# Latent attention on TensorE: transposes of two blocks back moved ahead of the present block's scores

## The chip, the cores and the metric

One core of a Trainium2 chip runs the kernel. The metric is device time in microseconds (us); lower is better. A measurement of this kernel is the median of several executions.

## What is computed

One decoder layer on 1024 prompt tokens and 8 new tokens. The part that the change touches is the causal latent attention over the prompt, 4 heads, swept in blocks of 128 queries:

```python
def block(i):
    qs, qr = query block i (latent part, rotary part)
    s = (qs @ ckv.T + qr @ krope.T) * MLA_SCALE
    s = where(key_pos <= qpos, s, -inf)
    p = softmax(s)
    return p @ ckv
```

Before it stand the input projection, decode attention and the gated linear attention; after it the output projection, LayerNorm and the MLP.

## The kernel before, in words

The program is written by hand for five engines, each with its own in-order stream of instructions; semaphores are the only link between them. The attention stage is `pe_mla` (L1690), `act_mla` (L1778) and `dve_mla` (L1809). Its unit of work is u = 8 h + i: head h (0 to 3), row block i (0 to 7), so 32 units. Unit u has i + 1 blocks of 128 keys. All three engines run a loop over v = 0, 1, ... in which step v treats several units at different depths. Matmuls are done in three passes of high and low parts.

On **TensorE**, step v is: `scores(v)` (L1691: 5 or 6 matmuls for up to 512 keys, 11 above, into two PSUM banks chosen by v % 2; from v = 2 it waits until the exponential of unit v - 2 is done); for v % 8 = 0 the head projections `pe_qk(v)`; `probabilities_T(v - 2)` (L1742: i + 1 transposes of the normalised rows of unit v - 2, four to a PSUM bank; it waits for the norm, semaphore `pn_done`, and for a free one of two transpose banks, `tp`, 4 and 5); for v = 6, 10, 14, ... `values(v - 3)` (L1720: four row blocks' product with V, after the last of them has been evacuated); else `pe_qk(v)` (L1656), which makes the next head's queries and keys: at steps 2 to 5 of head 0, 0 to 3 of heads 1 and 2, and not at all in head 3. After step 31 the first output-projection matmuls fill the places of the scores.

On **VectorE**, step v is: wait for `scores(v)`; row maximum (L1821) and bias (L1822); reciprocal and norm of unit v - 1 (L1826, L1828), which counts `pn_done`; at v = 6, 10, ... the evacuation of the values (L1814, `evacuate`); then the low part of the transposed probabilities of unit v - 2 (L1846), which frees the transpose bank; then low parts of head projections and weights.

```python
dve.wait_ge(sc_full, v + 1)
dlink(dve, dve.tensor_reduce(stat[:, v % 4, 0:1], sc_used(v), AX.XY, ALU.max))
dve.tensor_scalar(stat[:, v % 4, 1:2], ...).then_inc(nb_done, 1)
u = v - 1
...
dve.tensor_scalar(prow[:, u % 2, c], ...).then_inc(pn_done, 1)
```

On **ScalarE**, step v is: high part of the transposed probabilities of unit v - 2 (L1782), then the exponential of unit v (L1793); for v % 4 = 2 the exponential goes first, and the high part also waits for `values(v - 3)`. Head weights are split at v = 1, 6, 13 (L1558, L1562), and W_out's first tiles at v = 26, 28, 30 (L2042, L2047). SyncE loads the next head's weights and W_out tiles in this stage (`sp_mla`, L1855); POOL has nothing in it.

Of the kernel before, what the change touches and what calls it, by code (L numbers as in the profile page):

```python
# [75 lines left out]
def hymba_step(nc, a, out, scratch, zs, hvs, w2s):  # L76

    with ExitStack() as ctx:
# [1325 lines left out]
        def split(eng, name):  # L1404

            eng.wait_ge(ml_done, SPLITS.index(name) + 1)

        def passes(pe, o, pairs, stop=True, start=True):

            n = 3 * len(pairs)  # L1410
            for i, (w, x) in enumerate((w, x) for (wh, wl), (xh, xl) in pairs for w, x in ((wh, xh), (wh, xl), (wl, xh))):
                mm = pe.matmul(o, w, x, start=(start and i == 0), stop=(stop and i == n - 1))
            return mm
# [202 lines left out]
        UNITS = 8 * HEADS  # L1616
# [21 lines left out]
        def head_bank(h):  # L1638

            return wk if h else mb  # L1640

        def sc_view(u):

            i = u % 8
            w = max((i + 1) * P, 256)
            nb = 1 if w <= 512 else 2
            return psum[:, 2 * (u % 2):2 * (u % 2) + nb, 0:w // nb], nb, w // nb
# [5 lines left out]
        def blocks(u, g):  # L1653
            return range(4 * g, min(4 * g + 4, u % 8 + 1))

        def pe_qk(pe, v):  # L1656
            for kind, h, b in qk_tasks(v):
                key = (kind, h, b)
                pe.wait_ge(wh_lo, h + 1)
                wk.begin(pe, key)  # L1660
                if kind == "q":
                    wk.full(passes(pe, wk.of(key), [((wqh[:, k], wql[:, k]), (cqh[:, k, C2[b]], cql[:, k, C2[b]])) for k in range(3)]))
                else:
                    wk.full(passes(pe, wk.of(key), [((wqh[:, 3 + k], wql[:, 3 + k]), (ckh[:, k, C2[b]], ckl[:, k, C2[b]])) for k in range(2)]))
# [25 lines left out]
        def pe_mla(pe):  # L1690
            def scores(v):  # L1691
                h, i = v // 8, v % 8
                if i == 0:
                    bank = head_bank(h)
                    bank.read(pe, ("k", h, 1)), bank.read(pe, ("k", h, 0))
                    bank.read(pe, ("q", h, 1)), bank.read(pe, ("q", h, 0))
                    if h == 0:
                        gb.read(pe, ("gT", 7)), gb.read(pe, ("gTs",))
                        pe.wait_ge(masks_in, MASKS_IN)
                        split(pe, "kr")  # L1700
                        mb.read(pe, ("v", 2)), mb.read(pe, ("v", 3))
                    if h < 2:
                        pe.wait_ge(qs_stacked, QS_BASE + 32 * (h + 1))
                if v == 1:
                    mb.read(pe, ("v", 4)), mb.read(pe, ("v", 5))
                if v >= 2:
                    pe.wait_ge(ex_done, v - 1)
                s, nb, w = sc_view(v)
                qc = slice(i * P, (i + 1) * P)
                for p in range(nb):  # L1710
                    kc = slice(p * w, (p + 1) * w)
                    passes(pe, s[:, p, :], [((qh[h % 2][:, qc], ql[h % 2][:, qc]), (kn_hi[h][:, kc], kn_lo[h][:, kc]))], stop=False)
                    pe.matmul(s[:, p, :], qrs[:, HEAD[h], qc], krh[:, kc], start=False, stop=False)
                    if p == nb - 1:
                        d = 0 if i == 0 else w - P
                        pe.matmul(s[:, p, d:d + P], identr[:], causalr[:], start=False, stop=False)
                    mm = pe.matmul(s[:, p, :], qrs[:, HEAD[h], qc], krl[:, kc], start=False, stop=True)
                mm.then_inc(sc_full, 1)

            def values(u):  # L1720
                h, hf = u // 8, u % 8 // 4
                key = ("pv", h, hf)
                tp.read(pe, (u, len(range(1 + (u % 8 >= 4))) - 1))
                if hf:
                    tp.read(pe, (u, 0))
                wk.begin(pe, key)
                for j in range(4 * hf + 4):
                    q0 = max(0, j - 4 * hf) * P
                    for n, (vv, pp) in enumerate(((vh, pth), (vh, ptl), (vl, pth))):
                        mm = pe.matmul(wk.of(key)[:, q0:512], vv[:, j, HEAD[h] * P:(HEAD[h] + 1) * P], pp[:, j, q0:512],  # L1730
                                       start=(j == 0 and n == 0), stop=(j == 4 * hf + 3 and n == 2))
                wk.full(mm)

            def out_early(i, ms, u):

                pe.wait_ge(ex_done, u + 1)
                pe.wait_ge(mx_lo, i + 1)
                pe.wait_ge(wo_lo, i + 1)
                for m in ms:
                    out_matmul(pe, 0, m, i)  # L1740

            def probabilities_T(u):  # L1742
                pe.wait_ge(pn_done, u + 1)
                if u == 0:
                    mb.read(pe, ("v", 6)), mb.read(pe, ("v", 7))
                for g in range(1 + (u % 8 >= 4)):
                    tp.begin(pe, (u, g))
                    for j in blocks(u, g):
                        mm = pe.transpose(tp.of((u, g))[:, (j % 4) * P:(j % 4 + 1) * P], prow[:, u % 2, j * P:(j + 1) * P], ident)
                    tp.full(mm)  # L1750

            for v in range(UNITS + 3):
                if v < UNITS:
                    scores(v)
                if v == UNITS:
                    out_early(0, (0, 1), UNITS - 2)
                    out_early(1, (0, 1), UNITS - 2)
                if v == UNITS + 1:
                    out_early(0, (2, 3), UNITS - 1)
                if v == UNITS + 2:  # L1760
                    out_early(1, (2, 3), UNITS - 1)
                if v and v % 8 == 0:
                    pe_qk(pe, v)
                if 0 <= v - 2 < UNITS:
                    probabilities_T(v - 2)
                if v >= 3 and (v - 3) % 4 == 3:
                    values(v - 3)
                if v == 0 or v % 8:
                    pe_qk(pe, v)
# [225 lines left out]
        def out_matmul(pe, b, m, i):  # L1995
            mh, ml = mixs[b % 2] if b else mix_first
            k, w = K_ORDER[i], slice(m * P, (m + 1) * P)
            for n, (part, mx) in enumerate(((0, mh), (0, ml), (1, mh))):
                mm = pe.matmul(out_bank(KD * b + m), wohl[:, i, part, w], mx[:, k, :], start=(i == 0 and n == 0), stop=(i == KD - 1 and n == 2))
            return mm  # L2000
# [1203 lines left out]

        SP = [sp_project, sp_mla_in, sp_mla, sp_out, sp_hidden, sp_steps, sp_last]
        PE = [pe_project, pe_gla, pe_mla_in, pe_mla, pe_out, pe_hidden, pe_steps, pe_last]
        AC = [act_project, act_gla, act_mla_in, act_mla, act_out, act_hidden, act_steps, act_last]
        DV_ = [dve_project, dve_gla, dve_mla_in, dve_mla, dve_out, dve_hidden, dve_steps, dve_last]
# [124 lines left out]
```

## Time and profile before

| what | us |
|---|---|
| median of 3 runs | 1269.83 (1269.66 to 1270.19) |
| the profiled execution's own time | 1270.14 |
| its span, first to last instruction | 1268.5 |
| TensorE busy in the span | 1227.2 (97%) |
| VectorE / ScalarE busy | 822.4 (65%) / 561.6 (44%) |
| attention stage, some 373 to 505 of the span | 132 |

The time outside the span (1.6 us) is start and end of the program. Busy shares are averages over stages. A line of a timeline has the start, the duration, the engine, the line of the kernel, the operation and, in brackets, how long the engine stood idle before it and what released it. Matmuls overlap in their records (their ends are modelled), so the distance between two starts is the time that one takes on the path.

### The profile page before, as it was taken

The page shows a single profiled execution, that of the slowest core. Times are in us where ns is not written, and L with a number is a line of the kernel's source. Part 1 is how long each engine was busy: PE and PEld are TensorE (multiplying, and loading weights), DVE is VectorE, ACT ScalarE, POOL GpSimd, SP SyncE. Part 2 cuts the span into 40 slices and gives each one's busy share as a digit, 9 for nine tenths or more (in the row PEclk, how much of TensorE's full clock was granted, in tenths as well). Part 3 has the DMA queues.
Part 4 walks back from the last instruction along what each step waited for, and adds up shares of the span by engine and source line. Part 5 has one row for each costly group of instructions (what it writes and reads, how often), then busy time and mean ns, then how long its engine had stood idle before and what let it go on. Part 6 is the DMA issues. An engine that isn't in the chain of part 4 may idle for free. (4 is left out here: it accounts for less than half of the span.)

```text
span 1268.5 us, 24507 instructions
## 1 busy us (share of the span) xinstructions
PE 1227.2 (97%) x9666; PEld 1167.3 (92%) x9666; DVE 822.4 (65%) x1286; ACT 561.6 (44%) x927; POOL 170.3 (13%) x217
## 2 busy tenths in 40 slices
PE   6999999999899999999999999999999999999996
PEld 6988878999778888999999999999999999999995
DVE  4222213345887788767987877777668556668978
ACT  4232223233855458355554454444454332333435
POOL 3524333210000000231000000000000000000652
PEclk9899999999999999999999999999999999999998
DMA  7659888634320013432257877767697554454003
GB/s 293 210 166 309 267 287 281 194 110 139 114 55 11 1 51 112 151 106 67 76 213 247 294 256 267 273 263 278 209 326 259 198 200 170 167 198 169 32 27 109
DMA packets 116536, 226.92 MB, mean 179 GB/s; under 512 B 13203, under 2 KB 60581, under 8 KB 114118
## 3 DMA queue, kind: packets, MB, share of 16 engines
q1 hardware_dynamic: 110278, 208.57, 48.4%
q0 software_dynamic: 6144, 16.79, 4.2%
q8 instruction: 77, 1.26, 0.4%
q14 instruction: 37, 0.30, 0.1%
HBM read 165.54 MB, written 58.73 MB: 177 GB/s over the span
## 5 line engine op out<-in xcount | busy, mean ns | idle before, releaser
L2878 PE MATMUL psum<-step_hid_hi,step_w_hi 128*128 128x258 f32 x784 | 158.3, 283 | 1.3 <-DVE y_sums L2917 1.3
L2878 PE MATMUL psum<-step_hid_hi,step_w_lo 128*128 128x258 f32 x784 | 157.8, 283 | 0.0
L2878 PE MATMUL psum<-step_hid_lo,step_w_hi 128*128 128x258 f32 x784 | 157.3, 282 | 0.0
L365 PE MATMUL psum<-xTh,win_hi 128*128 128x344 f32 (+1 forms) x432 | 147.9, 342 | 9.6 <-DVE xTl L448 9.6
L365 PE MATMUL psum<-xTh,win_lo 128*128 128x344 f32 (+1 forms) x432 | 139.7, 323 | 0.0
L365 PE MATMUL psum<-xTl,win_hi 128*128 128x344 f32 (+1 forms) x432 | 139.7, 323 | 0.0
L2878 PEld LDWEIGHTS psum<-step_hid_hi,step_w_hi 128*128 128x128 f32 x784 | 122.1, 190 | 1.5 <-DVE step_w_lo L2853 1.5
L2878 PEld LDWEIGHTS psum<-step_hid_hi,step_w_lo 128*128 128x128 f32 x784 | 121.4, 190 | 0.0
L2878 PEld LDWEIGHTS psum<-step_hid_lo,step_w_hi 128*128 128x128 f32 x784 | 121.0, 189 | 0.0
L2495 PE MATMUL psum<-x_t_hi,w_variant_hi 128*128 128x258 f32 x512 | 103.8, 284 | 5.3 <-DVE hid_variants L2612 2.9
L2840 ACT ACTIVATE step_hid_hi<-step_hid_raw 128x2064 fp32r<-128x2064 f32 x21 | 40.6, 1935 | 148.8 <-PE psum L2878 132.4
L365 PEld LDWEIGHTS psum<-xTh,win_hi 128*128 128x128 f32 (+1 forms) x432 | 82.0, 190 | 23.8 <-issue 23.3
L2495 PE MATMUL psum<-x_t_lo,w_variant_hi 128*128 128x258 f32 x512 | 103.6, 284 | 0.0
L2495 PE MATMUL psum<-x_t_hi,w_variant_lo 128*128 128x258 f32 x512 | 103.1, 283 | 0.0
L2917 DVE TENSOR_TENSOR y_sums<-y_sums,psum 128x516 f32<-128x516 f32 x84 | 55.7, 687 | 49.8 <-PE psum L2878 49.8
L2495 PEld LDWEIGHTS psum<-x_t_hi,w_variant_hi 128*128 128x128 f32 x512 | 79.4, 190 | 6.8 <-issue 6.8
L279 POOL DMA_DIRECT2D v_pages<-in_pages x128 | 68.8, 538 | 115.7 <-issue 102.0
L3051 POOL TENSOR_TENSOR y_column_sums<-y_sums 128x516 f32<-128x516 f32 x2 | 3.5, 1737 | 589.0 <-DVE y_sums L2904 589.0
L365 PEld LDWEIGHTS psum<-xTl,win_hi 128*128 128x128 f32 (+1 forms) x432 | 82.0, 190 | 0.3
L365 PEld LDWEIGHTS psum<-xTh,win_lo 128*128 128x128 f32 (+1 forms) x432 | 81.8, 189 | 0.2
L2495 PEld LDWEIGHTS psum<-x_t_hi,w_variant_lo 128*128 128x128 f32 x512 | 79.7, 190 | 0.0
L2495 PEld LDWEIGHTS psum<-x_t_lo,w_variant_hi 128*128 128x128 f32 x512 | 79.3, 189 | 0.0
(423 smaller groups left out, 2986.0 us busy)
## 6 DMA issues: line engine op xcount, KB each, us to landing
step_hid_raw<-hid_rows SPq DMA_DIRECT2D x21, 1032.0 KB, 7.6
k_pages<-in_pages SPq DMA_DIRECT2D x128, 160.0 KB, 3.3
v_pages<-in_pages POOLq DMA_DIRECT2D x128, 128.0 KB, 4.8
w_raw<-in_w SPq DMA_DIRECT2D x16, 1024.0 KB, 5.0
hid_rows<-hid_variants SPq DMA_DIRECT2D x28, 516.0 KB, 3.0
step_w_raw<-w_sums SPq DMA_DIRECT2D x12, 1024.0 KB, 5.2
hid_rows<-hid_variants SPq DMA_DIRECT2D x14, 774.0 KB, 5.0
step_w_raw<-in_w SPq DMA_DIRECT2D x9, 1024.0 KB, 5.1
```

The lines of the kernel that those rows point to most:

```text
L279: eng.dma_start(dst[:, u % 2, j, :], src).then_inc(done[u % 2], 16)
L365: mm = pe.matmul(psum[0:M, 3 * (m % 2) + b, 0:BLK], w[:, m % 2, k, 0:M], x[:, k, b * BLK:(b + 1) * BLK], start=(k == 0 and i == 0), stop=( ...
L2495: mm = pe.matmul(o[:, s, :], w[:, k * P:(k + 1) * P], x[:, k, xv_cols(s)], start=(not more and k == 0 and i == 0), stop=(k == 3 and i == 2 ...
L2840: act.activation(vhh[r][:, 0:TH * G], hs[:, 0:TH * G], ACT.Copy).then_inc(pb_hi, 1)
L2878: mm = pe.matmul(slot(d)[:, s, :], wt[r][:, w], ht[r][:, TH * f + s * BW:TH * f + (s + 1) * BW], start=(f == 0 and i == 0), stop=(f == G - ...
L2917: dve.tensor_tensor(y, y, slot(d), ALU.add).then_inc(y_added, 1)
L3051: ins = pool.tensor_tensor(s, acc[:, KD * h + ms[0], :] if first and i == 1 else s, acc[:, KD * h + m, :], ALU.add)
```

## The change

In steps v = 4 to 31 with v % 8 above 3, the transposes of unit v - 2 are issued ahead of `scores(v)` and not behind it. That is 16 of the 32 steps (four in each head). The other streams (VectorE, ScalarE, SyncE, POOL) are unchanged, and so are all waits and buffers. No instruction is added or removed. After it a step of those reads on TensorE: transposes of v - 2, scores of v, then values (where v % 8 = 6) or head projections (head 0, v = 4 and 5).

```diff
--- before.py
+++ after.py
@@ -1750,6 +1750,9 @@
                     tp.full(mm)
 
             for v in range(UNITS + 3):
+                ahead = 4 <= v < UNITS and v % 8 > 3
+                if ahead:
+                    probabilities_T(v - 2)
                 if v < UNITS:
                     scores(v)
                 if v == UNITS:
@@ -1761,7 +1764,7 @@
                     out_early(1, (2, 3), UNITS - 1)
                 if v and v % 8 == 0:
                     pe_qk(pe, v)
-                if 0 <= v - 2 < UNITS:
+                if 0 <= v - 2 < UNITS and not ahead:
                     probabilities_T(v - 2)
                 if v >= 3 and (v - 3) % 4 == 3:
                     values(v - 3)
```

## Rows read from the trace of the kernel before

**Rows 1.** Windows, all engines: us, busy (count), granted clock, DMA share, GB/s

```profile
373.00:505.00 132.00, 123.83 (x745) 110.35 (x744) 100.75 (x217) 81.16 (x162) 0.00 (x0) 1.00 0.13 40
```

**Rows 2.** Waits in the same stretch: us in total, times, longest us

```profile
ACT pT_hi L1782 <- PE psum L1749: 21.7, 21, 2.1
...
PE psum L1749 <- DVE pT_lo L1846: 5.2, 8, 1.7
```

**Rows 3.** Timeline, TensorE, head 2: start, duration [idle before]

```profile
446.20 0.39 PE L1412 MATMUL psum<-ckv_hi,whead_lo 128*128 128x512 f32 x1
446.43 0.31 PE L1412 MATMUL psum<-kn_hi,q_odd_hi 128*128 128x320 f32 x1
...
448.02 0.49 PE L1749 MATMUL psum<-consts,p_rows 128*128 128x128 f32 x3
448.26 0.42 PE L1412 MATMUL psum<-kn_hi,q_odd_hi 128*128 128x384 f32 x1
...
450.20 0.60 PE L1749 MATMUL psum<-consts,p_rows 128*128 128x128 f32 x4
450.56 0.45 PE L1412 MATMUL psum<-kn_hi,q_odd_hi 128*128 128x448 f32 x1
...
452.77 0.71 PE L1749 MATMUL psum<-consts,p_rows 128*128 128x128 f32 x5
453.23 0.47 PE L1730 MATMUL psum<-pT_hi,v_hi 128*128 128x512 f32 x1
...
455.18 0.45 PE L1412 MATMUL psum<-kn_hi,q_odd_hi 128*128 128x512 f32 x1
...
457.65 0.82 PE L1749 MATMUL psum<-consts,p_rows 128*128 128x128 f32 x6
...
460.86 0.95 PE L1749 MATMUL psum<-consts,p_rows 128*128 128x128 f32 x7 [1.69 <-DVE pT_lo L1846]
```

**Rows 4.** Timeline, VectorE, head 2

```profile
446.06 0.42 DVE L1828 TENSOR_SCALAR p_rows<-p_rows,softmax_stats 128x384 f32<-128x384 f32 x1
...
449.40 0.49 DVE L1828 TENSOR_SCALAR p_rows<-p_rows,softmax_stats 128x512 f32<-128x512 f32 x1
...
451.72 0.55 DVE L1828 TENSOR_SCALAR p_rows<-p_rows,softmax_stats 128x640 f32<-128x640 f32 x1
452.18 0.68 DVE L1846 TENSOR_TENSOR pT_lo<-psum,pT_hi 128x512 fp32r<-128x512 f32 x1
...
456.06 0.89 DVE L1846 TENSOR_TENSOR pT_lo<-psum,pT_hi 128x512 fp32r<-128x512 f32 x2
...
460.03 1.01 DVE L1846 TENSOR_TENSOR pT_lo<-psum,pT_hi 128x512 fp32r<-128x512 f32 x2
```

**Rows 5.** Timeline, TensorE, heads 0 and 1

```profile
395.07 0.45 PE L1412 MATMUL psum<-kn_hi,q_odd_hi 128*128 128x512 f32 x1
...
401.01 0.93 PE L1749 MATMUL psum<-consts,p_rows 128*128 128x128 f32 x7
...
424.91 0.45 PE L1412 MATMUL psum<-kn_second_hi,q_even_hi 128*128 128x512 f32 x1
...
431.25 0.93 PE L1749 MATMUL psum<-consts,p_rows 128*128 128x128 f32 x7
```

**Rows 6.** Timeline, TensorE, head 3

```profile
471.96 0.39 PE L1412 MATMUL psum<-kn_last_hi,q_even_hi 128*128 128x320 f32 x1
...
479.40 0.33 PE L1749 MATMUL psum<-consts,p_rows 128*128 128x128 f32 x1 [0.34 <-DVE pT_lo L1846]
```

**Rows 7.** Timeline, VectorE, head 3

```profile
473.06 0.42 DVE L1828 TENSOR_SCALAR p_rows<-p_rows,softmax_stats 128x384 f32<-128x384 f32 x1
```

**Rows 8.** Windows: the one clock drop before the end, and head 2's waits

```profile
52.00:56.00 4.00, 4.00 (x66) 3.98 (x65) 0.00 (x0) 0.00 (x0) 0.71 (x2) 0.84 0.75 249
56.00:60.00 4.00, 4.00 (x15) 3.98 (x15) 0.23 (x1) 0.00 (x0) 3.58 (x7) 0.50 0.69 192
...
456.00:466.00 10.00, 7.45 (x50) 6.36 (x49) 8.88 (x22) 5.41 (x14) 0.00 (x0) 1.00 0.00 1
```

## The prediction

> **What bounds the kernel now.** I read the page first: TensorE is the engine with hardly a gap, and the chain that ended last is nearly all TensorE from the middle of the kernel on. The change touches only the attention stage, so I took its windows next: in 132 us TensorE is busy 123.8, VectorE 100.8, ScalarE 81.2, POOL not at all, DMA 13%, at full clock [rows 1]. The stage costs what TensorE's instructions take plus its waits, and it ends when TensorE gets through. Then the waits of this stretch: ScalarE waits 21.7 us for transposes, which looks like the thing to cure, but TensorE itself waits for only 5.2 us ahead of a transpose, eight times, for a transpose bank that VectorE frees [rows 2]. ScalarE's wait costs nothing as long as TensorE does not wait for what ScalarE makes. Last I read the timelines of TensorE and VectorE in head 2, which has no other work mixed in after its step 19, and asked at every step where TensorE is when the norm of the rows to be transposed ends. I write S20 for the scores of step 20 and T18 for the transposes of unit 18.
>
> **What the order of before hides.** VectorE normalises unit v - 2 in its own step v - 1, behind the row maximum of unit v - 1, and that needs S(v - 1) complete. So T(v - 2) is ready only some time after S(v - 1) ends. Before, S(v) stands in between and fills that time. The rows: S21 starts at 448.26, T19 at 450.20, with no idle; its norm ended at 449.40 + 0.49 = 449.89 [rows 3, 4]. With T19 ahead of S21 it would be wanted at 448.26, some 1.6 us too early. That pattern is what the change meets.
>
> **The change part by part.** Nothing is added or taken away: the same transposes, matmuls and waits, and no DMA issue moves in any queue. POOL has no work here. SyncE's head weights and W_out tiles follow the semaphores of VectorE and of the scores; they will shift with the stage, and I cost that at nothing because no wait of TensorE for them stands in this stretch. If their cover went, a load of some microseconds would show ahead of a head projection. What moves is 16 groups of transposes, and with each the wait on the norm and on the transpose bank. Behind that wait stand now, in TensorE's one in-order queue, the scores of v (for whose maximum VectorE waits, and after it ScalarE's exponential) and, at steps 6, the values. I price each step as the new distance on TensorE less the old one, in head 2. A released transpose starts 0.15 us after the end of its releaser: the first low part at 460.03 lasts some 0.68 as the one at 452.18, so it ends at 460.71, and T22 starts at 460.86 [rows 3, 4]. This latency is bounded by 0 and 0.15; I take 0.15, as it is measured on the same kind of wait.
> - Step 20. TensorE is free at 446.43, norm 18 ends at 446.48: a wait of 0.20, and T18's 0.24 goes in front of S20 (448.26 - 448.02). **0.44.**
> - S20 to S21. Before 1.83 (448.26 - 446.43). After: norm 19 ends 3.46 after S20's start (449.89 - 446.43), then 0.15, then T19's 0.36 (450.56 - 450.20): 3.97. **+2.14.**
> - S21 to S22. Before 2.30 (450.56 - 448.26). Norm 20 ends 4.01 after S21's start (451.72 + 0.55). T20 has five transposes; the fifth takes the other bank, which unit 19's low part frees at 452.18 + 0.68 = 452.86, 4.60 after S21's start; with 0.15 and the fifth's own 0.10 (T20's 0.46, from 452.77 to 453.23, less T19's 0.36) this makes 4.85. **+2.55.**
> - S22 to S23. Before 4.62, with T20 and the values of half a head inside. T21 needs the bank that the low part of unit 20 frees. This low part comes behind row maximum 22, the exponential of 22, the values' evacuation and ScalarE's high part: it starts at 456.06 and ends some 0.69 later, 6.19 after S22's start. With 0.15 and T21's 0.58 (0.11 more for each block than T20, rounded) it is 6.92. **+2.30.** The values (1.95, from 453.23 to 455.18) run inside this wait, so they hide 1.95 of it and no more.
> - S23 to T22, which is again in the old order. T22 waited 1.69 us before for a low part that follows row maximum 23: 5.68 from S23's start, by VectorE's chain. It stays 5.68, whether T21 stands in between or not. **0.** So T21's 0.58 is not given back: the wait grows by it.
>
> Head 2: 0.44 + 2.14 + 2.55 + 2.30 = **7.4 us**.
>
> Heads 0, 1 and 3 repeat it with differences.
> - Head 1: from S15 to T14 it took 431.25 - 424.91 = 6.34 before [rows 5], as head projections fill the place; after it the chain of 5.68 decides, so 0.66 comes back: **6.8**.
> - Head 0: its head projections stand at steps 4 and 5, now behind the scores and ahead of the next transposes, and cover the norm. Each is six matmuls at 0.23 us from start to start (446.43 - 446.20) [rows 3], 1.4 us. It also has no wait at its first step (0.20) and gets back 5.94 - 5.68 = 0.26 (401.01 - 395.07) [rows 5]. 7.4 - 2.8 - 0.2 - 0.3 = **4.1**.
> - Head 3 has no head projections in steps 24 to 27, so TensorE reaches T26 at 471.96, while norm 26 ends at 473.06 + 0.42 = 473.48 [rows 6, 7]: the first wait is 1.67 and not 0.20. It had already paid 0.34 for the bank at T28 [rows 6]. 7.4 + 1.5 - 0.3 = **8.6**.
>
> Sum 7.4 + 6.8 + 4.1 + 8.6 = **26.9 us**. The profiled execution took 1270.14 in all, 0.3 over the median, so the median goes from 1269.8 to some 1296.7. After the stage I count nothing as regained: the output projection starts in the order of before.
>
> TensorE's clock is the term with no row of this pattern. Head 2's stretch from 456 to 466, where TensorE was busy for 7.45 of 10 us with waits of up to 1.69, kept the clock at 1.00, that is 2.4 GHz [rows 3, 8]; in the sum I keep it so. The Trainium skill (TensorE: Matmul & The Clock Gate, "HAM oscillation — how this bites in real kernels") warns of just such a loop, in which bursts of matmuls between waits run at half the clock. By that page the sum would be larger by the price of the first rival below.
>
> **The rivals.**
> - *The clock falls in the new gaps.* In each head four bursts of 2 to 4 us alternate with waits of some 2 us. Where the clock did fall in this trace, after a run of 66 short matmuls in 4 us, 15 matmuls fitted into 4 us at 0.50 (1.2 GHz) [rows 8], so each such 4 us loses 2. One or two in each head cost 8 to 16 us: 1305 to 1313. Against it stands the window of 456 to 466. The gaps to come are longer and closer together than those; from which point it decides the rows can't say. **0.07**.
> - *The last wait is shorter.* If T21 found its bank free as soon as the values end, because evacuation and low part get earlier with an idle VectorE, the +2.30 would fall to little in all heads: 9 us less, 1288. For it: before, the evacuation stood waiting for TensorE. Against: the low part also waits for ScalarE's high part behind the exponential of 22. **0.08**.
> - *Faster.* Transposes earlier let ScalarE and VectorE free the banks earlier, and TensorE's 5.2 us of waits for them go: down to 1265. The place is T22 and T23 of each head, and it decides if the norm of v - 2 ends before S(v - 1) does. The rows say the norm ends 1.6 us after it; only if the waits on `pn_done` were free already could this win. **0.03**.
> - *Nothing to be seen*, as the waits only take the place of later ones. Against: the later ones sum to 5.2 of 26.9. That the order is not what the source says can be left out, since these streams are written out by hand. **0.02**.
>
> **The numbers.** The sum as worked out has 0.80. Its own range is 1291 to 1300: down by 16 latencies of 0.15 (2.4) and 3 for partly hidden waits, up by 3 for restarts of TensorE behind a wait, which I have only counted by their first matmul. The prediction is 1296.7. To take in part of the shorter case the range goes down to 1288, and up to 1303 for a brief fall of the clock. A measurement of this kernel can tell some 0.2%, 2.5 us. Faster by more: 0.03; within: 0.03; slower: 0.94.
>
> **What would show it.** In the profile after: TensorE's waits for the norm (L1828), with transposes as the waiting line, of some 2 us at steps 5 and 6 of heads 1, 2, 3 and some 0.5 to 1 in head 0; at every step 7 a wait of some 2 us for the low part (L1846); S20 to S21 near 4.0, S21 to S22 near 4.8, S22 to S23 near 6.9; S23 to T22 still 5.7; ScalarE's 21.7 us of waits for transposes lower; the attention stage at some 159 us. Right in size but wrong in cause it would be if matmuls got longer (the clock). It is wrong if T19 starts within 0.5 us of the end of S20, or if the stage grows by less than 18 us.

## The result and the profile after

The change makes the kernel slower: 1302.28 us median (1301.49 to 1302.94) against 1270.01, a ratio of 1.025 with a 95% interval of 1.0238 to 1.0263. The profiled execution took 1302.94, its span is 1301.3, 32.8 more than before.

Nearly all of it, 32.4 us, lies in the attention stage. The windows of the stage (us, then busy time and count of PE, PEld, DVE, ACT, POOL, granted clock, DMA share, GB/s):

```profile
373.00:540.00 167.00, 136.08 (x766) 118.28 (x765) 102.92 (x218) 81.55 (x162) 0.00 (x0) 0.96 0.11 37
```

The stage now reaches to some 537 and not 505; the window holds some 3 us of what follows. TensorE does the same work, and the granted clock is 0.96 where it was 1.00 [rows 1]. To compare kernels I take the distance from the start of the transposes of unit 1 to that of unit 31: 108.1 us before, 140.5 after, 32.4 more. From there to the end of the span it is 779.2 before and 779.6 after, so nothing is lost or given back later.

The waits of the stretch (us in total, times, longest):

```profile
DVE softmax_stats L1824 <- PE psum L1717: 35.9, 17, 4.1
...
ACT pT_hi L1785 <- PE psum L1749: 15.8, 17, 1.4
PE psum L1749 <- DVE pT_lo L1849: 14.5, 11, 2.3
PE psum L1749 <- DVE p_rows L1831: 13.4, 9, 2.0
```

TensorE's 5.2 us for transpose banks [rows 2] are 14.5, and 13.4 for the norm (L1831, L1828 before) are new. VectorE's wait for scores ahead of a row maximum is 35.9 us, and it was 3.2. ScalarE's wait for transposes, the largest sum in the list of before, did fall: 21.7 us then [rows 2], 15.8 now. It bought nothing.

Head 2 on TensorE, the steps of [rows 3]. A bracket is the idle time ahead of the row and its releaser:

```profile
462.48 0.55 PE L1749 MATMUL psum<-consts,p_rows 128*128 128x128 f32 x3
462.79 0.39 PE L1412 MATMUL psum<-kn_hi,q_odd_hi 128*128 128x320 f32 x1
...
466.37 0.65 PE L1749 MATMUL psum<-consts,p_rows 128*128 128x128 f32 x4 [1.76 <-DVE p_rows L1831]
466.78 0.42 PE L1412 MATMUL psum<-kn_hi,q_odd_hi 128*128 128x384 f32 x1
...
470.85 0.93 PE L1749 MATMUL psum<-consts,p_rows 128*128 128x128 f32 x5 [1.96 <-DVE p_rows L1831]
471.53 0.45 PE L1412 MATMUL psum<-kn_hi,q_odd_hi 128*128 128x448 f32 x1
...
477.87 0.85 PE L1749 MATMUL psum<-consts,p_rows 128*128 128x128 f32 x6 [2.10 <-DVE pT_lo L1849]
478.48 0.48 PE L1412 MATMUL psum<-kn_hi,q_odd_hi 128*128 128x512 f32 x1
...
484.22 1.72 PE L1749 MATMUL psum<-consts,p_rows 128*128 128x128 f32 x7 [2.35 <-DVE pT_lo L1849]
```

Scores 20 to scores 21 take 3.99 us (466.78 - 462.79), before 1.83; scores 21 to 22 take 4.75, before 2.30; scores 22 to 23 take 6.95, before 4.62; scores 23 to transposes 22 take 5.74, before 5.68. Now VectorE in the same steps, to see who releases:

```profile
464.65 0.82 DVE L1824 TENSOR_REDUCE softmax_stats<-psum 128x1 f32<-128x640 f32 x1 [0.63 <-PE psum L1717]
...
465.82 0.49 DVE L1831 TENSOR_SCALAR p_rows<-p_rows,softmax_stats 128x512 f32<-128x512 f32 x1
...
468.92 0.96 DVE L1824 TENSOR_REDUCE softmax_stats<-psum 128x1 f32<-128x768 f32 x1 [2.15 <-PE psum L1717]
...
470.24 0.55 DVE L1831 TENSOR_SCALAR p_rows<-p_rows,softmax_stats 128x640 f32<-128x640 f32 x1
470.70 0.68 DVE L1849 TENSOR_TENSOR pT_lo<-psum,pT_hi 128x512 fp32r<-128x512 f32 x1
...
473.95 1.09 DVE L1824 TENSOR_REDUCE softmax_stats<-psum 128x1 f32<-128x896 f32 x1 [2.56 <-PE psum L1717]
...
475.93 0.68 DVE L1817 COPY mixT<-psum 128x512 f32<-128x512 f32 x1
477.03 0.89 DVE L1849 TENSOR_TENSOR pT_lo<-psum,pT_hi 128x512 fp32r<-128x512 f32 x2 [0.42 <-ACT pT_hi L1785]
```

The norm of unit 19 stands behind the row maximum of unit 20 (464.65), starts at 465.82 and ends at 466.31; transposes 19 start at 466.37. The norm of unit 20 ends at 470.79, and transposes 20 start at 470.85. The low part of unit 20 starts at 477.03, behind the evacuation at 475.93, and its first piece ends some 0.69 later, at 477.72; transposes 21 start at 477.87. VectorE itself is idle for 0.6, 2.2 and 2.6 us ahead of the row maxima of units 20, 21 and 22: the two engines wait for each other in turn.

What the four steps do not explain is in heads 0 and 1. Head 1 on TensorE, transposes of unit 11 and a rotary matmul of the scores of step 14, and behind them the same matmul of head 2:

```profile
426.09 1.06 PE L1749 MATMUL psum<-consts,p_rows 128*128 128x128 f32 x4 [1.76 <-DVE p_rows L1831]
...
435.78 0.57 PE L1713 MATMUL psum<-krope_hi,qrope_stacked 128*128 128x448 f32 x1
...
473.23 0.37 PE L1713 MATMUL psum<-krope_hi,qrope_stacked 128*128 128x448 f32 x1
```

The rotary matmul of 448 columns takes 575 ns here, and 366 in head 2. The windows around them and, for comparison, in head 2:

```profile
421.00:429.00 8.00, 6.24 (x31) 5.51 (x30) 4.15 (x11) 3.59 (x8) 0.00 (x0) 0.82 0.00 0
429.00:437.00 8.00, 6.04 (x24) 5.15 (x23) 3.40 (x7) 1.71 (x3) 0.00 (x0) 0.75 0.00 0
469.00:477.00 8.00, 4.93 (x28) 4.33 (x28) 4.91 (x10) 2.76 (x6) 0.00 (x0) 1.00 0.00 1
```

The clock was granted at 0.82 and 0.75 in the mean of these stretches, which is time at 1.2 GHz mixed with 2.4. The transposes at 426.09, behind a wait of 1.76 us, are the first slow ones of head 1: 1.06 us for four, and 0.65 for four in head 2 (466.37). Head 0 has such a stretch too, behind the wait of 2.10 us ahead of transposes 5 (398.89), and there is one at transposes 22 (484.22), behind 2.35 us.

### The profile page after: what moved, and what is told of

It is laid out like the page before. It is cut to its first block and busy times, and to the rows that moved or that the text cites. A ratio compares the mean times of both kernels' runs of the same rounds, so it can differ in the third digit from the quotient of the medians.

```text
span 1301.3 us, 24507 instructions
## 1 busy us (share of the span) xinstructions
PE 1236.8 (95%) x9666; PEld 1172.3 (90%) x9666; DVE 822.2 (63%) x1286; ACT 560.9 (43%) x927; POOL 170.3 (13%) x217
```

## The experiments

The distances below are read from the timelines of each kernel, from the start of one group of transposes to the start of another. Each column but the last is one head: transposes 1 to 6, 6 to 14, 14 to 22, 22 to 30, and then 1 to 31 for the stage.

```
kernel                       head 0   head 1   head 2   head 3   stage
before                        19.83    30.24    29.61    26.27   108.08
the change                    25.56    40.26    37.15    35.37   140.47
the change again              23.98    37.15    40.24    35.23   138.73
row block 4 alone             19.82    30.59    29.93    28.12   110.59
row block 5 alone             20.03    32.34    31.48    27.45   113.44
row block 6 alone             20.36    31.87    31.53    28.41   114.30
row block 7 alone             21.94    34.77    32.06    28.69   119.59
gaps filled                   23.99    37.19    37.12    35.03   135.47
gaps filled, again            23.98    37.18    37.13    35.26   135.69
gaps filled, copy first       23.44    36.62    36.61    34.46   133.27
before, norm first            19.84    30.23    28.82    25.76   106.97
before, norm first, again     19.84    30.26    28.82    25.75   106.98
```

Distances that the clock does not touch repeat within 0.04 us in heads 0 to 2 (23.98 and 23.99, 37.15 to 37.19), so in this stage some tenths can be told. The totals of one kernel scatter more, by 1.3 to 7 us, and by 13 us (1300.06 to 1313.29) in the second measurement of the change.

**One row block at a time.** Four kernels, each with the transposes ahead in one of the four steps of each head:

```diff
-                ahead = 4 <= v < UNITS and v % 8 > 3
+                ahead = 4 <= v < UNITS and v % 8 == 4
```

and 5, 6, 7 in place of 4.

> The transposes go ahead of the scores in steps with v % 8 = 4 alone. My theory (the norm of v - 2 stands on VectorE behind the row maximum of v - 1, and what ran ahead of the transposes was its cover): here the head projections or the values still cover the norm, so heads 0 to 2 lose 0 to 0.2 us each and head 3, with nothing between the scores of step 27 and the transposes of unit 26, loses some 1.5 to 1.7. Sum 2 us, 1272, clock unchanged. Rival (the clock of TensorE is what costs): no gap of more than 1.7 us appears, so no loss beyond noise, 1270 to 1271. Rival (each place costs the same): a quarter of the loss, 8 us, 1278.

Measured: ratio 1.0018 (1.0008 to 1.0027), stage 2.5 us longer, of it 1.85 in head 3, 0.3 in heads 1 and 2 each and nothing in head 0. Head 3's transposes 26 wait for the norm alone:

```profile
474.64 0.55 PE L1749 MATMUL psum<-consts,p_rows 128*128 128x128 f32 x3 [1.34 <-DVE p_rows L1831]
```

> Only steps with v % 8 = 5. My theory: the transposes wait for the norm some 1.8 us in heads 1, 2, 3 and some 0.3 in head 0; the scores of step 6 follow those of step 5 directly. Sum 5.6 us, 1275.6 (1274.5 to 1277), clock 0.994 as before since each gap stands alone. Rival clock: the loss is in matmuls at half clock, and is then over 8 us or under 4. Rival equal places: 8 us, 1278.

Measured: ratio 1.0029 (1.0015 to 1.0044), stage 5.4 us longer, where 5.6 was expected: 0.2, 2.1, 1.9 and 1.2. Between transposes 1 and 31 the granted clock was 1.00.

> Only steps with v % 8 = 6. My theory: norm 20 and the bank that the fifth transpose takes decide; 2.1 us in heads 1, 2, 3 and 0.6 in head 0, sum 6.9, 1277 (1275.5 to 1278.5), clock 0.994. Rival clock: as in the run with row block 5. Rival equal places: 8 us, 1278.

Measured: ratio 1.006 (1.0043 to 1.0077), stage 6.2 us longer, where 6.9 was expected: 0.5, 1.6, 1.9 and 2.1. The clock was again 1.00 between transposes 1 and 31.

> Only steps with v % 8 = 7. Here the norm has had the values (1.95 us) as cover, so a theory of the norm alone gives a loss near 0 (1270 to 1271). My theory adds the transpose bank: the low part that frees it comes behind the exponential of step 6 and ScalarE's high part, which waits for the values; scores of step 6 to scores of step 7 take 6.9 us and not 4.6. 2.3 us in each head, less 0.3 (head 0), 0.7 (head 1) and 0.5 (head 3) given back: 7.8, 1277.8 (1276 to 1279.5), clock 0.994. The four single runs then sum to some 22 us, and the rest of the 32 of the whole change is the clock (5) and transposes that are paid twice in front of a wait (4).

Measured: ratio 1.008 (1.0054 to 1.0105), stage 11.5 us longer: 2.1, 4.5, 2.5 and 2.4, where 2.0, 1.6, 2.3 and 1.8 were expected. Transposes 13, in head 1:

```profile
430.13 0.90 PE L1749 MATMUL psum<-consts,p_rows 128*128 128x128 f32 x6 [2.66 <-DVE pT_lo L1849]
```

Transposes 21 and 22, in head 2:

```profile
463.76 0.84 PE L1749 MATMUL psum<-consts,p_rows 128*128 128x128 f32 x6 [1.55 <-DVE pT_lo L1849]
...
470.08 0.96 PE L1749 MATMUL psum<-consts,p_rows 128*128 128x128 f32 x7 [2.35 <-DVE pT_lo L1849]
```

Transposes 21 wait 1.55 us for the bank, although the values stand ahead of them. And transposes 22, which this kernel leaves in the old order, wait 2.35 and no longer 1.69 [rows 3]: the moved transposes are not given back. Head 1 is the exception, with 2.9 us more than expected. Its window, and VectorE ahead of it:

```profile
429.00:437.00 8.00, 6.87 (x30) 5.81 (x31) 2.80 (x6) 1.78 (x5) 0.00 (x0) 0.79 0.01 2
```

```profile
425.48 0.82 DVE L1562 TENSOR_TENSOR whead_lo<-whead_raw,whead_hi 128x640 fp32r<-128x640 f32 x1 [0.52 <-ACT whead_hi L1558]
426.22 1.08 DVE L1824 TENSOR_REDUCE softmax_stats<-psum 128x1 f32<-128x896 f32 x1
```

Two things make 2.7 of the 2.9 us. The clock fell behind the gap of 2.66 us, the longest in this kernel: transposes 13 to 14 take 7.89 us (430.13 to 438.02), and 21 to 22, at full clock, 6.32 (463.76 to 470.08), so 1.6 us are the clock's. And transposes 12 to 13 take 5.24, where 20 to 21 take 4.12, so 1.1 us are not: at step 13 VectorE makes the low part of head weights (425.48), and the row maximum of unit 14 starts only behind it, at 426.22. In the changed kernel this work falls into time in which VectorE waits (12 to 13 take 7.04 in its second execution, 20 to 21 take 7.02 in its first, both at full clock).

The place where a gap stands sets its price: 2.5, 5.4, 6.2 and, without the clock and that delay, 8.8 us. That sums to 22.9. What the whole change has beyond that without its clock, 4.6 of 27.5 us (below), I put down to the moved transposes (0.24 + 0.36 + 0.46 in a head, 4.2 in four): moved together they stand in front of the next wait each time, moved alone they only change places with the scores. No run shows this share by itself. The sum speaks against equal places and against a loss by the clock alone, since the first three lose up to 6.2 us in this stage with the clock at 1.00.

**The gaps filled.** Extra matmuls into the score bank that the scores then start anew, in the time in which TensorE would wait; they add work and take away nothing:

```diff
                 if ahead:
+                    n = (0, 8, 8, 7)[v % 8 - 4] if v > 7 or v == 7 else 0
+                    if n:
+                        pe.wait_ge(ex_done, v - 1)
+                        o, nb, w = sc_view(v)
+                        for _ in range(n):
+                            pe.matmul(o[:, 0, :], qrs[:, HEAD[v // 8], 0:P], krh[:, 0:w], start=True, stop=True)
                     probabilities_T(v - 2)
```

> The changed kernel with 7 or 8 extra matmuls (rotary queries by rotary keys, each starting the score bank anew, so that the scores overwrite them) ahead of the transposes at v % 8 = 5 and 6 of heads 1 to 3 and v % 8 = 7 of all heads: 1.4 to 1.6 us of work, less than the waits of 1.8 to 2.1. They add no time of their own. Theory that the falls of TensorE's clock take some 5 us of the 32: the granted clock in the attention stage goes from 0.96 to 1.00, all distances come to 4.0, 4.8 and 6.9, and the time is 1297 (1296 to 1298.5). Rival (the long distances in heads 0 and 1 come from something else, as a late norm or a bank): no change, 1302. Rival (the extra work is on the path): 1305 to 1325.

The first time the stage came out at 135.5, 5.0 us shorter than with the change, and the total at 1301.92, ratio 1.0235 (1.0218 to 1.0252): as expected in the stage, hardly less in the total, where 1296 to 1298.5 was expected. From transposes 31 to the end it was 783.1 and not 779.6. So both kernels ran side by side:

> The changed kernel once more, beside the next one on the same chip. In the attention stage (first start of the transposes of unit 1 to that of unit 31; 108.1 us before, 140.5 after) I expect 140 again, if the clock falls in the same places, and 135 to 142 if where it falls is a matter of chance. Total 1302 to 1303.

> The kernel with the gaps filled once more. On its first chip the attention stage was 5.0 us shorter than with the change, as the clock theory said, but the total only 0.4 us; the rest was lost some 450 us later, around a load of the MLP stage. Theory that this later loss is that stage's own scatter: on one chip, run beside the changed kernel, the total is 3 to 6 us below it. Rival (whatever is gained in the attention stage is given back later, as transfers then stand otherwise): again no difference in the total, with the stage 5 us shorter.

Measured: the change 1304.09 us (1300.06 to 1313.29), ratio 1.0269 (1.0243 to 1.0296); filled 1300.84 (1300.05 to 1302.98), ratio 1.0233 (1.022 to 1.0246). The stage took 138.7 and 135.7. The totals are 3 us apart by their medians, but their intervals overlap and the two profiled executions took 1302.76 and 1302.98; it is the stage that tells the kernels apart. Two things follow. Where the clock falls in the changed kernel differs from one execution to the other: this time heads 0 and 1 kept it, and head 2 lost 3.1 us (40.24 against 37.13). And with the gaps filled one fall is left, in both executions, at a gap that I had not filled: the 2.35 us ahead of transposes 22. The filled kernel's stage, the stretch around transposes 22 (at 480.76), and two of its filled gaps:

```profile
373.00:540.00 167.00, 151.82 (x877) 131.38 (x876) 106.63 (x222) 82.23 (x163) 0.00 (x0) 0.99 0.14 42
478.00:486.00 8.00, 5.57 (x32) 5.18 (x30) 7.18 (x18) 4.38 (x10) 0.00 (x0) 0.79 0.01 3
```

```profile
465.29 1.78 PE L1760 MATMUL psum<-krope_hi,qrope_stacked 128*128 128x448 f32 x8
467.41 0.93 PE L1749 MATMUL psum<-consts,p_rows 128*128 128x128 f32 x5 [0.34 <-DVE p_rows L1837]
...
472.18 1.83 PE L1760 MATMUL psum<-krope_hi,qrope_stacked 128*128 128x512 f32 x7
474.44 0.84 PE L1749 MATMUL psum<-consts,p_rows 128*128 128x128 f32 x6 [0.44 <-DVE pT_lo L1855]
```

The eight extra matmuls at 465.29 end in the gap, and transposes 20 still wait 0.34 behind them: the time from one group of transposes to the next is what it was (20 to 21 take 7.03 us, and 7.02 with the change), with TensorE busy in it. So the gaps are the price, and the clock comes on top with 3 to 5 us. The later loss of 3.8 us (783.1 in both profiled executions of the filled kernel) lies in the MLP stage, the most of it around 1000 us; the next kernel, filled as well, does not show it (779.8). Part of it is the clock again: from 1000 to 1010 it was granted at 0.83 in both filled executions, behind a wait of TensorE of 2.6 us for `y_sums`, and at 1.00 in the changed kernel and the next one, where this wait is 1.8 and 1.3 us. What makes the wait longer is open.

**The norm ahead of the row maximum**, on VectorE, in steps 3 to 6 of each head of the changed kernel:

```diff
+                norm_first = v < UNITS and 3 <= v % 8 <= 6
+                if norm_first:
+                    norm(v - 1)
                 if v < UNITS:
                     ...
                     dlink(dve, dve.tensor_reduce(stat[:, v % 4, 0:1], sc_used(v), AX.XY, ALU.max))
                     ...
+                if not norm_first:
+                    norm(v - 1)
```

> The changed kernel, with VectorE doing the norm of unit v - 1 ahead of the row maximum of unit v in steps with v % 8 = 3 to 6. Theory that the place of the norm behind the row maximum makes the waits at row blocks 5 and 6: the wait at block 5 goes (1.8 us in heads 1 to 3, 0.4 in head 0), that at block 6 falls to some 1 us, as the norm now follows its exponential, and that at block 7 stays at some 2, as it is the bank and not the norm. Some 9 us less, and 3 to 5 of clock: 1289 (1286 to 1294). Rival (the wait is for the exponential, wherever the norm stands): 1300 to 1303. Rival (the row maximum, now behind the norm, delays the exponential as much as it gains): 1297 to 1303.

Measured: 1296.58 us (1296.11 to 1297.4), ratio 1.0189 (1.0172 to 1.0206): 8 us less than the change in the ratio, and outside the range that I gave, near the 1297 of the last rival. TensorE's waits:

```profile
PE psum L1749 <- DVE pT_lo L1854: 18.8, 15, 2.4
PE psum L1749 <- DVE p_rows L1825: 2.5, 6, 0.7
```

The waits for the norm went from 13.4 to 2.5 us, as the theory says. Those for a bank rose from 14.5 to 18.8, and the clock was at 0.95 in the stage, lower than with the change. Head 2:

```profile
457.87 0.49 PE L1749 MATMUL psum<-consts,p_rows 128*128 128x128 f32 x3
...
460.64 0.66 PE L1749 MATMUL psum<-consts,p_rows 128*128 128x128 f32 x4 [0.70 <-DVE p_rows L1825]
...
463.42 0.66 PE L1749 MATMUL psum<-consts,p_rows 128*128 128x128 f32 x4 [0.27 <-DVE p_rows L1825]
465.14 0.33 PE L1749 MATMUL psum<-consts,p_rows 128*128 128x128 f32 x1 [1.06 <-DVE pT_lo L1854]
...
471.59 0.85 PE L1749 MATMUL psum<-consts,p_rows 128*128 128x128 f32 x6 [2.09 <-DVE pT_lo L1854]
```

Transposes 18 to 19 take 2.77 us (3.89 with the change) and 19 to 20 take 2.78 (4.48). So 2.8 us are gained here, which the rival does not allow for. Then the fifth transpose of unit 20 waits 1.06 for its bank: the low part that frees it comes behind the norm and the row maximum, and the norm had moved up only to wait for the exponential. Transposes 20 to 21 take 8.17 and no longer 7.02. I had not counted that. And transposes 21 to 22 (471.59 to 479.48) take 7.89, where they took 6.35: the clock was granted at 0.76 from 472 to 480. In head 2 the two losses take back nearly all of the gain.

**ScalarE's copy ahead of the exponential**, in the filled kernel at steps with v % 8 = 6 (and 5 extra matmuls in place of 7 in the gap at row block 7, which gets shorter):

```diff
-                    n = (0, 8, 8, 7)[v % 8 - 4] if v > 7 or v == 7 else 0
+                    n = (0, 8, 8, 5)[v % 8 - 4] if v > 7 or v == 7 else 0
...
-                exp_first = v % 4 == 2
+                exp_first = v % 4 == 2 and v % 8 != 6
+                if v % 8 == 6 and v < UNITS:
+                    wk.wait(act, ("pv", (v - 3) // 8, (v - 3) % 8 // 4))
```

> The kernel with the gaps filled, and on ScalarE in steps with v % 8 = 6 the high part of unit v - 2 ahead of the exponential of unit v (and 5 extra matmuls in place of 7 in the gap at row block 7). Theory that the wait at row block 7 is the chain values, exponential, high part, low part, bank: the high part can start when the values end, some 0.5 us earlier, and scores of step 6 to scores of step 7 fall from 6.95 to some 6.5 us: 2 us less in all in the stage. Rival (VectorE's evacuation and norm set this chain, not ScalarE): no difference.

Measured: stage 133.3, 2.4 us less than the filled kernel on the same chip, 0.5 to 0.6 in each of heads 0 to 2 and 0.8 in head 3, where this kernel also kept the clock at transposes 22; ratio 1.0225 (1.021 to 1.0241) beside 1.0233, which the totals alone cannot tell apart. ScalarE in step 22, first the filled kernel, then this one:

```profile
471.89 1.10 ACT L1802 ACTIVATE p_rows<-psum,softmax_stats,q_scale 128x896 f32<-128x896 f32 x1 [4.08 <-DVE softmax_stats L1831]
...
472.98 0.75 ACT L1791 ACTIVATE pT_hi<-psum 128x512 fp32r<-128x512 f32 x2
```

```profile
471.00 0.77 ACT L1791 ACTIVATE pT_hi<-psum 128x512 fp32r<-128x512 f32 x2 [4.57 <-PE psum L1730]
471.65 1.10 ACT L1804 ACTIVATE p_rows<-psum,softmax_stats,q_scale 128x896 f32<-128x896 f32 x1
```

and the transposes of units 20 and 21 in this one:

```profile
466.04 0.93 PE L1749 MATMUL psum<-consts,p_rows 128*128 128x128 f32 x5 [0.34 <-DVE p_rows L1839]
...
472.55 0.84 PE L1749 MATMUL psum<-consts,p_rows 128*128 128x128 f32 x6 [0.37 <-DVE pT_lo L1857]
```

The high part follows the values directly, and transposes 20 to 21 take 6.51 us where they took 7.03. So at row block 7 the wait is the chain through ScalarE: values, exponential, high part, low part, bank.

**The norm ahead of the row maximum in two steps of the kernel before.** In head 2 of before, VectorE stood idle ahead of row maximum 23, and the norm of unit 22 stood behind this maximum and ahead of the low part that TensorE waited for. In the kernel before, with the same `norm`:

```diff
+                norm_first = v in (23, 31)
```

> The kernel before, with the norm of unit v - 1 ahead of the row maximum of unit v in steps 23 and 31 alone, where VectorE stood idle 0.9 and 0.5 us ahead of this maximum. Theory that TensorE's waits of 1.7 and 0.95 us ahead of transposes 22 and 30 are VectorE's chain maximum, norm, low part: the norm (0.8 us) leaves this chain, and 0.7 us are gained in head 2 and 0.4 to 0.7 in head 3: 1268.7 (1268.2 to 1269.5). Rival (ScalarE's high part decides): no difference, 1270.0.

> The kernel before with the norm ahead of the row maximum in steps 23 and 31, once more, to narrow its interval. In its first run the stage was 1.1 us shorter (107.0 against 108.1) where 1.1 to 1.4 was expected. I expect the same 1.1 in the stage, and a ratio of 0.999 for the total.

Measured: ratio 0.9992 (0.9981 to 1.0004), then 0.9988 (0.998 to 0.9997), 1269.68 us beside 1271.17. The first interval includes no difference and the second hardly leaves it out; the first median, 1270.28, is above the 1268.2 to 1269.5 expected. The stage was 1.1 us shorter both times: 0.8 in head 2 (28.82 against 29.61) and 0.5 in head 3, less 0.2 at the last step. VectorE of the second run:

```profile
457.54 0.69 DVE L1822 TENSOR_SCALAR p_rows<-p_rows,softmax_stats 128x896 f32<-128x896 f32 x1
458.34 1.22 DVE L1830 TENSOR_REDUCE softmax_stats<-psum 128x1 f32<-128x1024 f32 x1
...
459.73 1.01 DVE L1851 TENSOR_TENSOR pT_lo<-psum,pT_hi 128x512 fp32r<-128x512 f32 x2
```

```profile
PE psum L1749 <- DVE pT_lo L1851: 4.1, 8, 0.9
```

The norm runs at 457.54, in what was idle time; the row maximum ends and the low part follows at once. TensorE's 5.2 us of bank waits are 4.1.

## Why the prediction came out as it did

- *The mechanism* was right: the norm stands behind the row maximum of the next unit, and the scores had been its cover. The four distances of head 2 were forecast at 3.97, 4.85, 6.92 and 5.68 us; they are 3.99, 4.75, 6.95 and 5.74.
- *The sum*: 26.9 us. Nearly without the clock the stage grew by 27.4 and 27.6 (filled kernels, 135.47 and 135.69 less 108.08; the one fall of the clock left in them stands in head 3). By heads: 4.1, 6.8, 7.4, 8.6 forecast; 4.2, 6.9, 7.5 and 8.8 to 9.0 measured in the filled kernels.
- *The latency of a release* was taken at 0.15 us for all waits. For the norm the transposes started 0.06 after its end (466.31 to 466.37, 470.79 to 470.85), for the bank of a group's first transpose 0.15, and for that of a fifth transpose 0.06 (below). So S21 to S22 came out at 4.75 and not 4.85. This is 0.1 us for a wait and is made up by small terms: T18's group took 0.31 in front of scores 20 and not 0.24.
- *The step that missed* is "in the sum I keep it so", the clock at 1.00 throughout. It fell to 1.2 GHz in places and cost 4.9 us in the profiled execution and some 3 in the second. That is nearly all of the 5.6 us between 1296.7 and 1302.3. The first rival had this mechanism on top of the sum, at a chance of 0.07 and a price of 8 to 16 us; it came true at less than its price. In the profiled execution the clock fell at four places, the low end of the rival's count; three of them (transposes 5 to 6, 11 to 12 and 12 to 13) took 1.6 us more each than the same distance at full clock, where the rival counted 2, and the fourth, at transposes 22, some 0.2. The window of 456 to 466 [rows 8], on which I relied, had fewer gaps and shorter ones than the changed kernel has.
- *Luck in the number*: 1302.28 lies outside the 1291 to 1300 of the sum, and inside the stated range by 0.7 us, because that had been stretched to 1303 for a brief fall of the clock. The second measurement of the same kernel, 1304.09 on another chip beside 1271.17 of before, lies outside both.
- *The waits named ahead* came: 2 us for the norm at row blocks 5 and 6, 2.1 us for the bank at row block 7, and ScalarE's waits for transposes lower. Head 0 waited 0.36 and 0.56 at row blocks 5 and 6, near the "0.5 to 1".
- *The rival of a shorter last wait* (1288) fell: run by itself, the fourth step cost its 2.1 to 2.5 us in heads 0, 2 and 3. *Faster* fell by the 5.2 us themselves, which rose to 14.5.

The Trainium skill (TensorE: Matmul & The Clock Gate, "HAM oscillation — how this bites in real kernels") tells of bursts of matmuls between waits that run at half the clock. Here rows of the changed kernel agree in some of its bursts: 575 ns in place of 366 for the same matmul. The waits of that page's loop are of some 3 to 5 us, for a DMA; here the clock fell behind waits of 1.76 to 2.35 us for VectorE, so that loop is near this one and not "just such a loop", as the prediction has it.

## What to carry to other kernels

A wait of an engine off the critical path is no gain to be had: ScalarE's wait for transposes fell by 6 us and the kernel lost 32. Before an instruction is moved ahead of another, look in the consumer's trace at when its operand is ready, and at what stood in between: with two engines that take turns, that work is the cover of the partner's chain. And a gap of TensorE costs more than its length where what follows it runs at half the clock.

## What the runs showed of the hardware

- The granted clock of TensorE fell in the middle of the attention stage, behind some of the new gaps of 1.76 to 2.35 us and not behind others as long (the wait of 1.76 us ahead of transposes 19 in the first execution). It fell in heads 0 and 1 in one profiled execution and in head 2 in another of the same kernel, and at transposes 22 in both, for 3 to 5 us of loss in all; in the kernel with row block 7 alone it fell behind a gap of 2.66 us. One such fall made a distance of 6.3 us between two groups of transposes 1.6 us longer, in three kernels' traces (the change, row block 7 alone, the norm first). Gaps filled with matmuls whose result is thrown away kept it up but for one place, behind a gap left unfilled, and did not lengthen the stage.
- A transpose started 0.06 us after the end of the norm that it waited for, and the first of a group 0.15 us after the end of the low part that freed its bank. A fifth transpose, held up inside its group, started 0.06 us after the end of its low part: before, at 479.40 [rows 6], behind one that ended at 479.34, and with the norm first at 465.14, behind one that ended at 465.08.
